# The last 14 weight pieces of an eight-core encoder trunk as paced 64-row halves, and fewer TensorE instructions

## The diff under test

`PACED` is piece 70 of 0 to 83. Pieces 70 to 81 are issued as rows 0 to 63 and rows 64 to 127, each half after the same half of the piece two places ahead has landed. Piece 82 keeps its two column halves and piece 83 its four quarters, the first half of them issued after the lower half of the piece two ahead has landed, the rest after the upper. Pieces 80 and 81 are no longer column halves that TensorE can use one by one. On TensorE, waits on semaphores that an earlier wait already covers are gone; `final_wide` is laid out so that four transposes do what eight products did; and the warming products are one of 512 columns ahead of each of pieces 6 to 9 of the 11, in place of two of 256 columns ahead of each of pieces 2 to 9.

```diff
--- before.py
+++ after.py
@@ -65,7 +65,10 @@
 LATE_ORDER = (1, 5, 2, 6, 3, 7, 0, 4, 8, 9)
 
 LAST = L * NP - 1
-PARTS = {LAST - 3: 2, LAST - 2: 2, LAST - 1: 2, LAST: 4}
+PARTS = {LAST - 1: 2, LAST: 4}
+
+
+PACED = LAST - 13
 
 C_MIX, C_FFN = 0, L * KT
 C_SCALE = C_FFN + L * KT
@@ -152,7 +155,7 @@
         sig1 = [work[:, i * P:(i + 1) * P] for i in range(2)]
         gate1 = [work[:, (2 + i) * P:(3 + i) * P] for i in range(2)]
         act1 = [work[:, (4 + i) * P:(5 + i) * P] for i in range(2)]
-        final_wide = work[:, 6 * P:6 * P + BANK].rearrange("p (k t) -> p k t", k=KT)
+        final_wide = work[:, 6 * P:6 * P + BANK].rearrange("p (k n) -> p k n", n=P)
         final_gain = work[:, 3 * BANK:4 * BANK]
         y = work[:, 4 * BANK:5 * BANK]
         squares1 = work[:, 5 * BANK:6 * BANK]
@@ -248,6 +251,7 @@
 
         loaded = [sem(f"loaded{i}") for i in range(RING)]
         part_loaded = {n: [sem(f"part_loaded{n}_{i}") for i in range(1, PARTS[n])] for n in PARTS}
+        upper_loaded = {n: sem(f"upper_loaded{n}") for n in range(PACED, LAST - 1)}
         hi_ready = sem("hi_ready")
         lo_dve = sem("lo_dve")
         lo_pool = sem("lo_pool")
@@ -359,6 +363,15 @@
             for l in range(L):
                 sources += [w_in[l, i] for i in range(N_KVP + N_P2 + N_Q)] + [w_o[l, i] for i in range(N_O)]
                 sources += [w_gu[l, i] for i in range(N_GU)] + [w_dn[l, i] for i in range(N_DN)]
+
+            def half_landed(n, half):
+                if half and n in upper_loaded:
+                    sp.wait_ge(upper_loaded[n], 16)
+                elif half and n in part_loaded:
+                    sp.wait_ge(part_loaded[n][parts(n) // 2 - 1], 16)
+                else:
+                    sp.wait_ge(loaded[buffer_of(n)], landed(n))
+
             sp.dma_start(x_home[:, :], xT_in).then_inc(xT_loaded, 16)
             for n, source in enumerate(sources):
                 if n == 4:
@@ -377,8 +390,17 @@
                     sp.wait_ge(piece_done, user + 1)
                 else:
                     sp.wait_ge(piece_done, n - RING + 1)
-                for part, signal in zip(piece_parts(n), [loaded[buffer_of(n)]] + part_loaded.get(n, [])):
-                    sp.dma_start(piece(n)[:, part], source[:, part]).then_inc(signal, 16)
+                if n < PACED:
+                    sp.dma_start(piece(n), source).then_inc(loaded[buffer_of(n)], 16)
+                elif n < LAST - 1:
+                    half_landed(n - 2, 0)
+                    sp.dma_start(piece(n)[0:CH, :], source[0:CH, :]).then_inc(loaded[buffer_of(n)], 16)
+                    half_landed(n - 2, 1)
+                    sp.dma_start(piece(n)[CH:P, :], source[CH:P, :]).then_inc(upper_loaded[n], 16)
+                else:
+                    for i, (part, signal) in enumerate(zip(piece_parts(n), [loaded[buffer_of(n)]] + part_loaded[n])):
+                        half_landed(n - 2, 0 if i < parts(n) // 2 else 1)
+                        sp.dma_start(piece(n)[:, part], source[:, part]).then_inc(signal, 16)
 
             sp.wait_ge(y_first_ready, 1)
             sp.wait_ge(y_second_ready, 1)
@@ -760,7 +782,8 @@
                             ALU.mult).then_inc(xg_ready, 1)
             v.wait_ge(rms_ready, 4)
             v.reciprocal(rstd[:, 3:4], rms[:, 3:4]).then_inc(rstd_ready, 1)
-            v.tensor_copy(final_wide, cols[:, C_FINAL:C_FINAL + KT].unsqueeze(2).to_broadcast([P, KT, CH])).then_inc(final_wide_ready, 1)
+            v.tensor_copy(final_wide.rearrange("p k (h t) -> p k h t", h=2),
+                          cols[:, C_FINAL:C_FINAL + KT].rearrange("p (h k) -> p k h", h=2).unsqueeze(3).to_broadcast([P, KT // 2, 2, CH])).then_inc(final_wide_ready, 1)
             v.wait_ge(rstd_ready, 4)
             for u in range(UNITS):
                 v.wait_ge(sig1_ready, u + 1)
@@ -786,6 +809,8 @@
                     pe.wait_ge(part_loaded[n][part - 1], 16)
                 else:
                     pe.wait_ge(loaded[buffer_of(n)], landed(n))
+                    if n in upper_loaded:
+                        pe.wait_ge(upper_loaded[n], 16)
 
             def turn_x(e):
                 for h in range(2):
@@ -797,7 +822,6 @@
 
             def project_first(n, into, older, k0, k1, width):
 
-                pe.wait_ge(xg_ready, (k1 - 1) // (KT // 2) + 1)
                 arrived(n)
                 for k in range(k0, k1):
                     mm = pe.matmul(into, xg0[:, k, 0:P], piece(n)[:, (k - k0) * width:(k - k0 + 1) * width], start=k == 0, stop=k == KT - 1)
@@ -817,7 +841,6 @@
 
             def project_own(n, into, k0):
 
-                pe.wait_ge(xg_ready, 7 if n >= NP + GU0 else 6)
                 arrived(n)
                 for k in range(KT // 2):
                     for h in range(2):
@@ -834,12 +857,14 @@
                     return mm
 
                 pe.wait_ge(hi_ready, split_count(n))
-                pe.wait_ge(x_hi_ready, k0 // (KT // 2) + 1)
+                if n < GU0 + 2:
+                    pe.wait_ge(x_hi_ready, n - GU0 + 1)
                 products(x_hi, w_hi, start=True)
                 pe.wait_ge(lo_dve, split_count(n))
                 pe.wait_ge(lo_pool, split_count(n))
                 products(x_hi, w_lo)
-                pe.wait_ge(x_split, k0 // (KT // 2) + 1)
+                if n < GU0 + 2:
+                    pe.wait_ge(x_split, n - GU0 + 1)
                 products(x_lo, w_hi, stop=True).then_inc(piece_done, 1)
 
             def accumulate(n, k0, last):
@@ -894,16 +919,16 @@
                             mm.then_inc(half_done, 1)
                 mm.then_inc(piece_done, 1)
 
-            def keep_warm(products):
-
-                for _ in range(products):
-                    pe.matmul(b[7][:, 0:HALF], ident, pool_rows[:, 0:NG, :], start=True, stop=True)
+            def keep_warm():
+
+                pe.matmul(b[7], ident, pool_mat[:, :, :, :].rearrange("p g w q -> p (g w q)"), start=True, stop=True)
 
             pe.wait_ge(rel_ready, 1)
             for j in range(NT):
                 mm = pe.matmul(b[4 + j // 2][:, j % 2 * HALF:j % 2 * HALF + REL], rel[:, j * P:(j + 1) * P], onehot, start=True, stop=True)
             mm.then_inc(bias_gathered, 1)
 
+            pe.wait_ge(xg_ready, 1)
             project_first(0, b[0], b[2], 0, KT // 2, BANK)
             pe.wait_ge(ones_rows_set, 1)
             pe.wait_ge(edges_loaded, 16)
@@ -914,6 +939,7 @@
             for part in (slice(0, CH), slice(CH, P)):
                 mm = pe.matmul(b[6][part, 1:2], squares_T[:, P:P + CH], ones[:, :], start=True, stop=True)
             mm.then_inc(squares_summed, 1)
+            pe.wait_ge(xg_ready, 2)
             project_first(1, b[0], b[2], KT // 2, KT, BANK)
             pe.wait_ge(edges_set, 1)
             project_first(P2, b[3][:, 0:HALF], b[7][:, 0:HALF], 0, KT, HALF)
@@ -989,8 +1015,6 @@
             for u in range(UNITS):
                 if u == 0:
                     pe.wait_ge(xg_ready, 4)
-                if u >= 4:
-                    pe.wait_ge(act_ready, u - 3)
                 for i in range(2):
                     project_split(GU0 + 2 * u + i, b[4 + u % 4], i * KT // 2)
                 if u:
@@ -998,7 +1022,8 @@
             for i in range(N_DN):
                 if i == 1:
                     turn_act(UNITS - 1)
-                pe.wait_ge(act_split, i + 1)
+                if i <= 2:
+                    pe.wait_ge(act_split, i + 1 if i < 2 else UNITS)
                 accumulate_split(DN0 + i, 2 * i, i == 0, i == N_DN - 1)
 
 
@@ -1008,6 +1033,7 @@
             project_both(NP + P2, b[3][:, 0:HALF], 0, KT, HALF)
             pe.wait_ge(kvp_scaled, 2)
             pe.transpose(b[5][:, 0:P], z[:, 0, 0:P], ident).then_inc(k_turned, 1)
+            pe.wait_ge(xg_ready, 6)
             project_own(NP + Q0, b[1], 0)
             pe.wait_ge(p2_scaled, 2)
             for w in range(NG):
@@ -1058,9 +1084,8 @@
                     pe.wait_ge(act_own_ready, u - 1)
                 pe.transpose(b[u % 2][:, 0:P], act1[u % 2], ident).then_inc(act1_turned, 1)
 
+            pe.wait_ge(xg_ready, 7)
             for u in range(UNITS):
-                if u >= 4:
-                    pe.wait_ge(act1_ready, u - 3)
                 for i in range(2):
                     project_own(NP + GU0 + 2 * u + i, b[4 + u % 4], i * KT // 2)
                     if u == i == 0:
@@ -1073,8 +1098,7 @@
                 if u == 2:
                     pe.wait_ge(final_wide_ready, 1)
                     for k in range(KT // 2):
-                        for h in range(2):
-                            mm = pe.matmul(b[3][h * CH:(h + 1) * CH, k * P:(k + 1) * P], final_wide[:, h * KT // 2 + k, :], ident, start=True, stop=True)
+                        mm = pe.transpose(b[3][:, k * P:(k + 1) * P], final_wide[:, k, :], ident)
                     mm.then_inc(final_spread, 1)
             pe.wait_ge(final_ready, 1)
             for c in range(2):
@@ -1082,9 +1106,10 @@
             for i in range(N_DN):
```

(7 more changed lines are left out.)

## The program it belongs to

```python
def reference(x, w_in, w_o, attn_sink, rel_bias, pool_w, pool_scale, norm_mix, norm_ffn,
              w_gate, w_up, w_down, norm_final):
    bias = _band_bias(rel_bias)
    ...
    for l in range(DEPTH):
        h = _rmsnorm(x, norm_mix[l])
        z = h @ w_in[l]
        q = z[..., :nq]
        k = z[..., nq:nq + nkv]
        v = z[..., nq + nkv:nq + 2 * nkv]
        p = z[..., nq + 2 * nkv:]
        a = _window_sink_attention(q, k, v, attn_sink[l], bias)
        m = _multiscale_pool(p, pool_w[l], pool_scale[l])
        x = x + jnp.concatenate([a, m], axis=-1) @ w_o[l]
        h = _rmsnorm(x, norm_ffn[l])
        x = x + (jax.nn.silu(h @ w_gate[l]) * (h @ w_up[l])) @ w_down[l]
    return _rmsnorm(x, norm_final)
```

## Where the time went without the edit

| | |
|---|---|
| median of 3 runs | 282.11 us (281.5 to 316.82) |
| profiled execution | 283.33 us, span of its slowest core (core 6) 281.4 us |
| spans of the cores | 277.0 to 281.4 us, granted TensorE clock 0.995 to 1.000 |
| busy: PE, DVE, ACT, POOL | 252.7, 131.6, 112.9, 105.8 us |
| moved by DMA | 90.03 MB, mean 320 GB/s |
| chain that ended last | PE 46%, DMA 26%, DVE 21% |

### Profiler output for the unedited kernel

How to read it: one execution, slowest core, us unless ns; L and a number is a source line. 1 busy time by engine, 2 the same in 40 slices (tenths; PEclk the granted TensorE clock), 3 DMA queues, 4 the chain that set the end, 5 groups by cost and what they waited for, 6 DMA issues and landing times.

```text
span 281.4 us, 3503 instructions; the slowest of 8 cores (277.0 to 281.4 us)
## 1 busy us (share of the span) xinstructions
PE 252.7 (90%) x1376; PEld 165.8 (59%) x1376; DVE 131.6 (47%) x157; ACT 112.9 (40%) x165; POOL 105.8 (38%) x60
## 2 busy tenths in 40 slices
PE   0799999887999999998999999987999996799983
PEld 0545566436888888886877646523666653455551
DVE  0519017367799999999599631312211110000001
ACT  2301228467887777873984020451311110110002
POOL 2019100463899999999599700000000000000000
PEclk9999999999999999999999999999999999999998
DMA  6999999999999999999999999999999999999961
GB/s 156 321 316 350 344 337 346 342 344 345 331 304 330 325 351 348 328 330 344 330 335 326 338 334 352 331 340 347 330 349 330 345 333 337 327 347 292 328 217 42
DMA packets 13616, 90.03 MB, mean 320 GB/s; under 512 B 1536, under 2 KB 1696, under 8 KB 3360
## 3 DMA queue, kind: packets, MB, share of 16 engines
q1 hardware_dynamic: 13328, 89.53, 95.1%
q10 hardware_dynamic: 272, 0.28, 0.4%
HBM read 89.54 MB, written 0.26 MB: 319 GB/s over the span
## 4 chain that ended last, share of the span: by engine, by line
PE 46%; DMA 26%; DVE 21%; ACT 4%; issue 1%; ACTq 0%
DVE w_lo L592 15%; DMA late<-in_w_gu 13%; DMA raw<-in_w_dn 11%; PE banks L859 10%; PE banks L803 7%; PE banks L832 5%; PE banks L815 4%; PE banks L824 4%; DMA tabs<-in_tabs 3%; PE banks L881 3%; PE banks L850 2%; PE banks L891 2%; PE banks L807 2%; ACT w_hi L397 2%; DVE work L730 2%; DVE work L728 1%
## 5 line engine op out<-in xcount | busy, mean ns | idle before, releaser
L585 POOL TENSOR_TENSOR w_lo<-raw,w_hi 128x640 fp32r<-128x640 f32 x33 | 95.2, 2917 | 35.7 <-ACT w_hi L397 35.7
L592 DVE TENSOR_TENSOR w_lo<-raw,w_hi 128x1408 fp32r<-128x1408 f32 x33 | 77.2, 2371 | 11.7 <-ACT w_hi L397 11.6
L397 ACT ACTIVATE w_hi<-raw 128x2048 fp32r<-128x2048 f32 x33 | 62.6, 1914 | 9.4 <-PE banks L832 5.1
L824 PE MATMUL banks<-late,x_own 128*64 128x256 f32 x208 | 24.2, 382 | 4.4 <-DMA late<-in_w_gu 2.6
L832 PE MATMUL banks<-w_hi,x_hi 128*128 128x512 f32 x88 | 24.6, 401 | 0.9 <-ACT x_hi L461 0.9
L832 PE MATMUL banks<-w_hi,x_lo 128*128 128x512 f32 x88 | 23.6, 390 | 0.0
L832 PE MATMUL banks<-w_lo,x_hi 128*128 128x512 f32 x88 | 23.6, 390 | 0.0
L824 PEld LDWEIGHTS banks<-late,x_own 128*64 128x64 f32 x208 | 14.9, 137 | 11.8 <-issue 3.5
L767 DVE SCALAR_TENSOR_TENSOR work<-banks,rstd,work 128x128 f32<-128x128 f32 x11 | 3.9, 351 | 38.0 <-ACT work L519 38.0
L824 PE MATMUL banks<-raw,x_own 128*64 128x256 f32 x176 | 20.5, 383 | 0.6 <-DMA raw<-in_w_gu 0.6
L519 ACT ACTIVATE work<-banks,rstd 128x128 f32<-128x128 f32 x11 | 4.1, 368 | 38.2 <-PE banks L824 38.2
(11 more groups left out here) (188 smaller groups left out, 299.4 us busy)
## 6 DMA issues: line engine op xcount, KB each, us to landing
raw<-in_w_gu SPq DMA_DIRECT2D x31, 1024.0 KB, 32.2
late<-in_w_gu SPq DMA_DIRECT2D x13, 1024.0 KB, 28.5
raw<-in_w_dn SPq DMA_DIRECT2D x11, 1024.0 KB, 11.7
late<-in_w_dn SPq DMA_DIRECT2D x7, 1024.0 KB, 33.9
raw<-in_w_in SPq DMA_DIRECT2D x6, 1024.0 KB, 10.1
late<-in_w_in SPq DMA_DIRECT2D x4, 1024.0 KB, 16.4
late<-in_w_o SPq DMA_DIRECT2D x4, 1024.0 KB, 27.0
raw<-in_w_o SPq DMA_DIRECT2D x4, 1024.0 KB, 10.7
```

What stands on the lines that cost most here:

```text
L397: a.activation(w_hi[:, place(n), :], piece(n), ACT.Copy).then_inc(hi_ready, 1)
L585: g_.tensor_tensor(w_lo[:, place(n), LO_DVE:], piece(n)[:, LO_DVE:], w_hi[:, place(n), LO_DVE:].bitcast(F32), ALU.subtract).then_inc(lo_po ...
L592: v.tensor_tensor(w_lo[:, place(n), 0:LO_DVE], piece(n)[:, 0:LO_DVE], w_hi[:, place(n), 0:LO_DVE].bitcast(F32), ALU.subtract).then_inc(lo_ ...
L824: mm = pe.matmul(into[h * CH:(h + 1) * CH, 0:HALF], x_own[:, k0 + k, 0:CH], piece(n)[:, k * BANK + h * HALF:k * BANK + (h + 1) * HALF], st ...
```

## A guess before measuring

The prediction took the weight stream, not TensorE, to bound the kernel where the change acts. From 282.1 us it subtracted 1.3 us for a more even stream end, giving 280.8 us, range 277.8 to 286.

## Measured

Slower: a run takes 8.1% more time than it did.

The changed kernel takes 305.5 us (median of 4 runs, 305.01 to 318.23) where the kernel before took 282.18 us on the same chip: a ratio of 1.0809, 95% interval 1.0769 to 1.085. It is 8% slower, 23 us. One run of each kernel was slow (318.23 and 316.82 us), and the ratio compares the others. The slowest core's span is 303.9 us against 281.4.

What follows compares the result with a forecast made beforehand.

Steps and rivals of the forecast that it cites:

- the rate of a half: In the paced stream, 64-row halves had no cost term; a 1 MB piece was taken at about 3.2 us.
- the strongest way to the other side: Over 14 pieces, engines writing half the partitions collide or fast ones idle: 14% slower, 288 us; loss over 2%: 0.14.
- the waits for landing cost nothing: In the paced issue, waiting for landings costs 0 as long as 1.5 pieces, 4.6 us, are always on their way.
- pacing would even out the end of the stream: At the stream's end, engines kept within about two pieces finish more evenly: 3 us at most, 1.3 us expected.
- the TensorE part is worth about nothing: On TensorE, most of the 125 dropped instructions stand where it waits for data anyway; no gain beyond the 1.3 us.
- the fewer warming products give back about 1 us a piece: On TensorE, a lagging core regains about 1 us a piece from fewer warming products, counted inside the same 1.3 us.

## Looking back

### Why the prediction was wrong

The forecast was 280.8 us, no change beyond 2%, with 277.8 to 286 us as the range; the kernel took 305.5 us.

**The main cause** is the rate of transfers that write only partitions 0 to 63 or only 64 to 127. The 12 pieces cut into such row halves ran at 216 to 219 GB/s on all eight cores, where the kernel before had 320 to 332 GB/s in the same part of the span (235 to 270 us). That is 4.86 us a piece in place of 3.2, so 12 x 1.66 = 20 us. It was shown from two sides on one chip, where the kernel before took 286.4 us. With the halves cut by columns, so that each touches all 128 partitions, and the order and pacing of the changed kernel, the rate was 284 to 312 GB/s and the time 293.6 us, 1.024 of before in place of 1.081. And with 64-row halves left as they were but written to partitions 32 to 95, the rate was 301 to 318 GB/s and the time 290.8 us (one run): same rows, same bytes, same packets, same pacing, other partitions. The same chip also ran the row halves, without the waits for landings, and they stayed at 223 to 252 GB/s and 307.5 us. The page SBUF — State Buffer of the Trainium skill (Door 1: The DMA port swizzle) says that partitions 0 to 63 reach the 8 even ones of 16 ports and 64 to 127 the 8 odd ones, each port good for about 27.2 GB/s; by its formula 32 to 95 reach all 16. Its asymptote for 8 ports is 218 GB/s, and the traces agree with it to 1%.

**The step of the prediction that failed** is the rate of a half: the sum of the forecast let a 64-row half move at the rate of a whole piece, a term of nothing, and it measured 20 us. The prediction did name the mechanism, 16 engines writing to half of the partitions, as the strongest way to the other side, but priced it at a stream 14% slower for 14 pieces and 288 us, and gave a loss over 2% a chance of 0.14. The stream took 52% longer per piece (4.86 over 3.2), for the 12 pieces that are cut by rows; the last two stayed column halves and quarters. No row of the kernel before shows a 64-partition load, so the profile alone could not price it. 16 engines at 324 GB/s move 20 GB/s each. By the figures of the page of the Trainium skill named above, two of them on one port of 27.2 GB/s would get 13.6 each, 218 GB/s together, an estimate of 4.8 us a piece that could have been had beforehand.

**That deeper queues would blur it.** The prediction did not say this, but it was the way in which row halves might have been harmless: engines that are ahead write the upper half while others write the lower one. With the waits taken away and the row halves kept, up to 19 pieces deep, the kernel still took 307.5 us (1.068 of before) at 223 to 252 GB/s.

**That the waits for landing cost nothing** as long as 1.5 pieces are on their way: wrong too, as the size of a term. With column halves and the pacing the kernel was 1.024 of before (1.0185 to 1.0293), about 7 us. No run had column halves without the pacing, so this is the price of both together. On its slowest core a share of 0.90 and 245 GB/s stood between 225 and 235 us, where the queue that ran far ahead has to drain down to two pieces, and 306 GB/s after it. The kernel with the issue of before and only TensorE's part of the change, on the same chip, had 337 and 327 GB/s there. By these rates the paced stream was 2.8 us behind at 235 us and 5 us behind at 270 us, an estimate, out of the 6.8 us between the two spans (289.9 and 283.1 us). The rest lies in the end, where TensorE was late: on that core the granted clock was 0.50 between 274 and 276 us, after stretches in which it waited for pieces, and from 273.5 to 284.3 us the chain was TensorE's alone.

```profile
274.00:276.00 2.00, 2.00 (x13) 1.36 (x11) 0.00 (x0) 0.00 (x0) 0.00 (x0) 0.50 0.98 252
```

What in the pacing costs the rate is open. On another chip, where the kernel before took 296.3 us at a lower granted clock, column halves paced four places ahead took 296.6 us, and whole pieces paced two ahead 1.005 of before (0.9987 to 1.0111).

**That pacing would even out the end of the stream**, worth up to 3 us, of which 1.3 were counted: the mechanism is there. In the changed kernel the DMA share fell from 0.92 to 0.04 from one stretch of 2 us to the next on the slowest core, where before it faded over three. But the gain of 3 us at most is smaller than the 7 us that pacing and column halves cost, and part of it was lost again: with pieces 4.9 us apart the granted clock was 0.50 between 292 and 294 us, a warming product took 2.04 us in place of 1.12, and the last product ended about 4 us behind the stream (298.2 against 294), where before it ended about 1.3 us behind (276.2 against 275).

**That the TensorE part is worth about nothing**, since TensorE waits for data: right. With the issue of the kernel before and only TensorE's part of the change the kernel took 0.9966 of before (0.9941 to 0.9992), 1.0 us less. One detail was wrong: that the fewer warming products give back about 1 us a piece. The one product of 512 columns takes 1.12 us, as the two of 256 did (1.13 us), so only pieces 2 to 5, which have none now, give it back.

The sum on the slowest cores' spans, 22.5 us: pieces 20, the dip at the first wait 2.2, the even end -3 at most, the last product's lag 4.2 - 1.3 = 2.9, which makes 22. These are estimates from the traces; the dip is that of the slowest core, and the even end is put at its most.

### What to carry to other kernels

Cut a load in two by columns, not by partitions, when the stream is what bounds the kernel: 64 rows to partitions 0 to 63 or 64 to 127 ran at two thirds of the rate of the same bytes over all 128. Read the rate beside the DMA share, since a share of 1.02 stood beside 217 GB/s. And before pacing a saturated stream to even out its end, set what the last microseconds can give back (here 3 us) against what the pacing costs all along (here 7 us, with halves cut by columns).

### What the runs showed of the hardware

- Which 64 partitions a transfer writes decides its rate: 216 to 219 GB/s for 0 to 63 or 64 to 127, 301 to 318 GB/s for 32 to 95, with the same rows, bytes and pacing.
- The DMA engines read as busy in both cases (share 1.02 and 0.99).
- Alternating lower and upper halves in a deep queue brought 223 to 252 GB/s, not the 320 to 332 of whole pieces.
- The last two pieces, cut by columns, went at 398 and 336 GB/s for 2 us each right behind the slow row halves, above the 324 of the steady stream; on core 0 they reached 401. Why they went faster than that is not shown.
- When pieces come 4.9 us apart and TensorE works on each for 1.95 us, the granted clock falls to 1.2 GHz for stretches (0.66 over 5 us), though not in all of them (1.00 between 255 and 260 us). With pieces every 3.2 us and all the warming products it was 1.00 on all eight cores between 235 and 270 us; with fewer of them 1.00 on five and 0.95 on three.
